# A two-layer hybrid decoder: the S5 stage's order of work, load order and setup arithmetic rearranged

## The chip, the cores and the metric

One core of a Trainium2 chip runs the whole program. The metric is device microseconds of that core for one execution; smaller is better.

## What is computed

The input is 512 tokens of 1024 features. Cut to what matters, the reference is:

```python
h = x
for layer in range(2):
    if layer == 0:
        hn = rmsnorm(h, norm_mix[0])
        h = h + s5_mixer(hn, ...)            # 64 groups of 16 channels, 64 complex states each
    else:
        k, v = shared_kv(h, norm_kv, w_kv, b_kv)
        hn = rmsnorm(h, norm_mix[1])
        h = h + swa_sink_attention(hn, k, v, w_q, b_q, sinks, w_o, b_o)
    h = h + square(relu(rmsnorm(h, norm_mlp[layer]) @ w_mlp_in[layer])) @ w_mlp_out[layer]
return rmsnorm(h, norm_final)

def s5_mixer(u, ...):
    lam_bar = exp(lam * dt)                              # complex, 64 groups x 64 states
    bu = u_group @ (((lam_bar - 1) / lam) * b)
    states = associative_scan(s[t] = lam_bar * s[t-1] + bu[t])
    y = gelu(real(states @ c) + d_skip * u)
    val, gate = split(y @ w_glu + b_glu, 2)
    return val * sigmoid(gate)
```

The change touches only the S5 mixer and what is loaded around it. The MLPs, the attention and the final norm are as they were.

## The kernel before

The five engines and the queue of transfers each have a program of their own, in the order written in the code; they meet through counting semaphores. SyncE (SP) issues every transfer in its program order and blocks at each wait.

**Setup.** VectorE computes the powers of lam_bar and the input coefficients as one chain of small operations, each waiting for the one before (`link`). ScalarE supplies exponentials, sines and, in before, the two squares of the real and imaginary part of lam. Some operands are kept in PSUM (`in_ps`), others in SBUF (`in_sb`). GpSimd (POOL) multiplies the parameters by the norm weights and clears three buffers (`p_0`, `st`, `toep`).

**Octets.** The 64 groups are worked off in eight octets, o = 0 to 7 (`NO`). A step is J = 8 tokens, so there are 64 steps. For each octet:

- VectorE: `project_mul`, `project_sum` (with POOL's `project_im`) make the projection `p_ri`; `run_states` rotates, scans and rotates back into `st`. `frame(c)` makes the phases for octets 2c and 2c+1, four times in all.
- POOL: `weights_mul`, `weights_sum` make the output weights `w_ri` (three buffers, `w_0`, `w_1`, `w_2`); `inputs` normalises the input.
- ScalarE: `copy_p`, `evacuate_v`, `evacuate_k` move data out of PSUM and into place; `frame(c)` takes sines and squares of the phases; `gelu`; `y_to_hi` copies the turned output to `hid`.
- TensorE: `fold` transposes the projection (line 1003), `lags` makes the Toeplitz kernel (lines 1032 and 1036), `sums` makes the scan's input (line 1016), `turn_y` transposes the output (line 1066), `outputs` adds the Toeplitz part (line 1047) and the state part (line 1054).
- VectorE's `y_to_lo` (line 768) subtracts the high part of the output, so that the products after it work on a pair (high, low). It waits for `y_to_hi`, and `turn_y` of the next octet waits for it, as both use one PSUM bank.
- SP: `toeplitz(o)` issues eight transfers (line 298) that place the kernel in `toep`, after `evacuate_k(o)`.

**The hand-over to the GLU.** Every weight matrix comes as panels of 128x1024 float32 (512 KB) into two slots of `raw`. POOL splits each panel into a high and a low part (`split`: lines 332, 405, 408), counted by `w_split`, and TensorE multiplies with three products for each pair of tiles. There are 164 panels. `paired(U_GLU, ...)` (lines 1078 to 1080) works on the first two panels and stands among the last octet's work in TensorE's program; it begins with a wait for `w_split` of both. In before, `w_2` lies in the memory of `h`, so that `h` is loaded when `outputs(5)` is done, behind the last Toeplitz transfers; `raw` has memory of its own and its first two panels are loaded at the start.

Of the kernel before, what the change touches and what calls it, by code (L numbers as in the profile page):

```python
# [14 lines left out]
P = 128  # L15
D = 1024
L = 512
# [66 lines left out]

SETUP_EXP, SETUP_PH, SETUP_L, SETUP_X, SETUP_MS = 4, 10, 23, 43, 47
SETUP_R8, SETUP_RSTD = 6, 10
T_DMA = 16 * J
# [8 lines left out]
def build(nc, panels, xu_d, x_d, lam_d, prm_d, dd_d, cst_d, mask_d, col_d, out_d):  # L96
    ctx = ExitStack()
    with ctx:
# [5 lines left out]


        before = ExitStack()
        w_2 = sb("w_2", [P, 2, OGP, J + 1, C], where=before)
        before.close()
        h = sb("h", [P, KT, L])
        raw = sb("raw", [P, 2, D])  # L110
# [166 lines left out]
        @block.sync  # L277
        def _(sp):
            sp.dma_start(lam[:], lam_d).then_inc(s_lam, 16)
            sp.dma_start(prm[:], prm_d).then_inc(s_prm, 16)  # L280
            sp.dma_start(cst[:], cst_d).then_inc(s_cst, 16)
            sp.dma_start(dd[:], dd_d).then_inc(s_dd, 16)
            for c in range(4):
                part = slice(2 * c * OCT, (2 * c + 2) * OCT)
                sp.dma_start(xy[:, part, :], xu_d[:, part, :]).then_inc(s_xu[c], 16)
            sp.dma_start(col[:], col_d).then_inc(s_col, 16)
            for s in range(2):
                sp.dma_start(raw[:, s, :], panels[s]).then_inc(raw_in[s], 16)

            def toeplitz(o):  # L290

                q = o % 2
                wait(sp, k_evac, 4 * o + 4)
                wait(sp, zeroed, 3)
                wait(sp, y_mm, o - 1)
                for j in range(J):
                    r = J - 1 - j
                    sp.dma_start(toep[r * C:(r + 1) * C, q, :, :, j * C:],  # L298
                                 k_out[q][:, :, :, 0:(J - j) * C]).then_inc(t_in[q], 16)

            for o in range(NO):
                toeplitz(o)

            wait(sp, y_mm, NO - 2)
            sp.dma_start(h[:], x_d).then_inc(s_h, 16)
            for u in (2, 3):
                wait(sp, w_split, u - 1)
                sp.dma_start(raw[:, u % 2, :], panels[u]).then_inc(raw_in[u % 2], 16)
            for u in range(4, 8):
                wait(sp, w_split, u - 1)  # L310
                sp.dma_start(raw[:, u % 2, :], panels[u]).then_inc(raw_in[u % 2], 16)
            wait(sp, y_lo, KT)
            sp.dma_start(mask[:], mask_d).then_inc(s_mask, 16)
            with sp.Fori(4, NU // 2) as i:
                for s in range(2):
                    sp.wait_ge(w_split, 2 * i + s - 1)
                    sp.sem_inc(passed, 1)
                    sp.dma_start(raw[:, s, :], panels[2 * i + s]).then_inc(raw_in[s], 16)
            for m in range(KT):
                wait(sp, out_t, m + 1)  # L320
                sp.dma_start(out_d[m], h[:, m, :]).then_inc(out_s, 16)
            sp.wait_ge(out_s, 16 * KT)
# [3 lines left out]
        def _(pool):  # L326
# [6 lines left out]

            nc.gpsimd.memset(gate_sb[:], 0.0)

            def weights_mul(o):
# [31 lines left out]
            tt(b_sum, PR("b_re"), PR("b_im"), add).then_inc(setup_p, 1)  # L368
            nc.gpsimd.memset(p_0[:], 0.0).then_inc(zeroed, 1)
            nc.gpsimd.memset(st[:], 0.0).then_inc(zeroed, 1)  # L370
            nc.gpsimd.memset(toep[:], 0.0).then_inc(zeroed, 1)
            wait(pool, s_dd, 16)
# [50 lines left out]
        def _(a):  # L423
# [6 lines left out]
            act_fn(mag_ps, mag_arg[:], ACT.Exp).then_inc(setup_a, 1)  # L430
            act_fn(small[:, 6], small[:, 1], ACT.Square).then_inc(setup_a, 1)
            act_fn(small[:, 7], LM("a_im"), ACT.Square).then_inc(setup_a, 1)
            a.wait_ge(setup_a, 3)
# [3 lines left out]
            act_fn(sin_l[:], ph_ps, ACT.Sin, scale=TWO_PI).then_inc(setup_a, 1)  # L437
            a.wait_ge(setup_a, 7)
            act_fn(sq_ps, cos_l[:], ACT.Square).then_inc(setup_a, 1)
# [57 lines left out]
            for o in range(NO):  # L497
# [6 lines left out]
                if o + 1 < NO:  # L504
                    evacuate_k(o + 1)
                if o > 0:
                    y_to_hi(o - 1)
                if o + 1 < 4:
                    frame(o + 1)
            gelu(NO - 1)  # L510
# [88 lines left out]
        def _(v):  # L599
# [39 lines left out]
            assert count[0] == SETUP_PH  # L639
            link(ts(in_ps(13), in_ps(2), float(J), None, mul))  # L640
            link(ts(turn8_int[:], in_ps(13), ROUND, ROUND, add, sub))
            link(tt(turn8[:], in_ps(13), turn8_int[:], sub))
            wait(v, setup_a, 5)
            link(tt(in_ps(6), in_sb(6), in_sb(7), add))
            link(nc.vector.reciprocal(in_sb(8), in_ps(6)))

            link(ts(in_ps(7), tanh_ps[:, 1], -1.0, 1.0, mul, add))
            link(nc.vector.reciprocal(in_sb(7), in_ps(7)))
            link(stt(in_sb(7), tanh_ps[:, 1], 2.0, in_sb(7), mul, mul))
            wait(v, setup_a, 9)  # L650
            link(tt(lim_ps, sin_l[:], mag_ps, mul))
# [79 lines left out]
            def run_states(o):  # L731
# [22 lines left out]
                v.wait_ge(rot, 8 * o + 8)  # L754
                wait(v, zeroed, 3)
                wait(v, y_mm, o - 1)
# [13 lines left out]
            wait(v, setup_p, 4)  # L770
            project_mul(0)
            project_sum(0)
            mean_square()
            frame(0)
# [4 lines left out]
            for o in range(1, NO):  # L779
                if o + 1 < NO:  # L780
                    project_mul(o + 1)
                    project_sum(o + 1)
                if o > 1:
                    y_to_lo(o - 2)
                run_states(o)
                if o + 1 < 4:
                    frame(o + 1)
            y_to_lo(NO - 2)
            y_to_lo(NO - 1)
# [198 lines left out]
        def _(pe):  # L988
# [32 lines left out]
            def lags(o):  # L1021
# [4 lines left out]
                if o == 0:  # L1026
                    wait(pe, setup_p, 5)
                halves = (slice(0, 64), slice(64, P))
                for g2 in range(2):
                    for ri in range(2):  # L1030
                        for half, r in enumerate(halves):
                            mm(ps[r, 2, g2 * P:(g2 + 1) * P], p_0[:, ri, 2 * half + g2].rearrange("p e c -> p (e c)"),  # L1032
                               w_ri[o % 3][:, ri, 2 * half + g2, 0:J, :].rearrange("p j c -> p (j c)"),
                               start=(ri == 0), stop=False, skip_group_check=True)
                    for r in halves:
                        last = mm(ps[r, 2, g2 * P:g2 * P + C], ident[r, r], dd[r, 0, o, g2, :], start=False, stop=True,
# [46 lines left out]

            fold(0)
            sums(0)
            lags(0)
            for o in range(NO):
                if o + 1 < NO:
                    fold(o + 1)
                    lags(o + 1)  # L1090
                    sums(o + 1)
                    if o > 0:
                        turn_y(o - 1)
                else:
                    wait(pe, v_evac, NO)
                    paired(U_GLU, 0, hid[:, 0], (y_lo, 1), range(2))
                    turn_y(o - 1)
                    paired(U_GLU, 0, hid[:, 0], (y_lo, 1), range(2, 4))
                outputs(o)
# [296 lines left out]
```

## Time and profile before

| | us |
|---|---|
| median of 3 runs | 1139.53 |
| lowest, highest | 1138.16, 1139.55 |
| the profiled execution | 1139.55 |
| its span, first to last instruction | 1137.7 |
| TensorE busy in the span | 1084.1 (95%) |
| VectorE busy | 640.1 (56%) |
| GpSimd busy | 718.9 (63%) |
| ScalarE busy | 202.7 (18%) |

The profile is of one execution. The span is shorter than the time by 1.85 us, which lie around it. TensorE's mean granted clock is 0.98 of its full speed.

### The profile page before, as it was taken

What the parts mean: (1) busy time and instruction counts of PE and PEld (TensorE: products, weight loads), DVE (VectorE), ACT (ScalarE), POOL (GpSimd) and SP (SyncE); (2) the same over time, 40 slices, a digit from 0 to 9 for tenths busy, and PEclk for the clock granted to TensorE, in tenths of its full rate; (3) what the DMA queues carried; (4) which work ended last, traced back from release to release, by engine and by line L of the source; (5) the groups of instructions that cost most, each with busy time, mean ns of one, the idle gap of its engine ahead of it and who ended that gap; (6) DMA issues with size and microseconds to landing.
All of it is one profiled execution on the core that took longest, in us unless ns stands there. A gap on an engine that the chain in (4) does not pass through costs nothing.

```text
span 1137.7 us, 16116 instructions
## 1 busy us (share of the span) xinstructions
PE 1084.1 (95%) x5720; PEld 879.7 (77%) x5720; DVE 640.1 (56%) x766; ACT 202.7 (18%) x439; POOL 718.9 (63%) x563
## 2 busy tenths in 40 slices
PE   4889999999999999999999999969999999999995
PEld 1778788788888888888788888757888888888884
DVE  7996574776316316417837876586762263164164
ACT  4763111111001001001105445111110010010000
POOL 7995977587667666667753220486766676676650
PEclk9799999999999999999999999989999999999998
DMA  4224332232222222222221110132223222222211
GB/s 184 33 33 134 130 111 92 74 111 92 93 92 93 92 93 93 99 98 89 90 81 62 38 38 1 38 111 66 101 92 98 93 99 99 93 92 93 92 56 74
DMA packets 34720, 97.91 MB, mean 86 GB/s; under 512 B 11120, under 2 KB 11504, under 8 KB 34416
## 3 DMA queue, kind: packets, MB, share of 16 engines
q1 hardware_dynamic: 34672, 97.24, 25.9%
q8 instruction: 34, 0.56, 0.2%
q14 instruction: 14, 0.11, 0.0%
HBM read 92.77 MB, written 2.10 MB: 83 GB/s over the span
## 4 chain that ended last, share of the span: by engine, by line
PE 84%; issue 4%; DVE 4%; ACT 3%; POOL 2%; DMA 2%; SPq 1%; DVEq 1%; ACTq 0%; POOLq 0%
PE ps L1114 23%; PE ps L1116 23%; PE ps L1115 23%; PE ps L1230 3%; PE ps L1207 2%; PE ps L1078 2%; PE ps L1079 2%; PE ps L1080 2%; PE ps L1219 1%; DVE act L803 1%; SPq L298 1%; DMA raw<-panels_in 1%; PE ps L1054 1%; PE ps L1016 1%; PE ps L1032 1%
## 5 line engine op out<-in xcount | busy, mean ns | idle before, releaser
L408 POOL TENSOR_TENSOR w_lo<-raw,w_hi 128x1024 fp32r<-128x1024 f32 x164 | 421.6, 2571 | 13.7
L1114 PE MATMUL ps<-hid,w_hi 128*128 128x512 f32 x736 | 294.7, 400 | 2.8 <-issue 1.9
L1116 PE MATMUL ps<-hid,w_lo 128*128 128x512 f32 x736 | 291.7, 396 | 0.0
L1115 PE MATMUL ps<-hid,w_hi 128*128 128x512 f32 x736 | 291.7, 396 | 0.0
L332 POOL TENSOR_TENSOR gate_sb<-gate_sb 128x1 f32<-128x1 f32 x164 | 42.5, 259 | 363.1 <-PE ps L1116 314.5
L1114 PE MATMUL ps<-act,w_hi 128*128 128x512 f32 x464 | 183.7, 396 | 1.2 <-DVE act L803 1.2
L1116 PE MATMUL ps<-act,w_lo 128*128 128x512 f32 x464 | 183.5, 396 | 0.0
L1115 PE MATMUL ps<-act,w_hi 128*128 128x512 f32 x464 | 183.5, 395 | 0.0
L405 POOL TENSOR_SCALAR w_hi<-raw 128x1024 fp32r<-128x1024 f32 x164 | 180.4, 1100 | 0.0
L862 DVE TENSOR_TENSOR h<-ps,h 128x512 f32 x64 | 44.2, 690 | 236.7 <-PE ps L1116 236.7
L1114 PEld LDWEIGHTS ps<-hid,w_hi 128*128 128x128 f32 x736 | 138.6, 188 | 36.9 <-issue 2.0
L1116 PEld LDWEIGHTS ps<-hid,w_lo 128*128 128x128 f32 x736 | 138.7, 188 | 33.6
L1115 PEld LDWEIGHTS ps<-hid,w_hi 128*128 128x128 f32 x736 | 138.7, 188 | 33.1
L851 DVE TENSOR_TENSOR hid<-t,hid 128x512 fp32r<-128x512 f32 x64 | 129.3, 2020 | 44.9 <-ACT hid L543 44.9
L543 ACT ACTIVATE hid<-t 128x512 fp32r<-128x512 f32 x64 | 40.7, 635 | 470.1 <-DVE t L849 470.1
L1114 PEld LDWEIGHTS ps<-act,w_hi 128*128 128x128 f32 x464 | 87.2, 188 | 22.6 <-DVE act L803 1.6
L1116 PEld LDWEIGHTS ps<-act,w_lo 128*128 128x128 f32 x464 | 87.2, 188 | 21.1
L1115 PEld LDWEIGHTS ps<-act,w_hi 128*128 128x128 f32 x464 | 87.2, 188 | 21.0
L847 DVE SCALAR_TENSOR_TENSOR t<-ps,rstd 128x512 f32<-128x512 f32 x64 | 44.2, 690 | 64.3 <-PE ps L1116 64.0
L849 DVE TENSOR_TENSOR t<-t 128x512 f32<-128x512 f32 x64 | 67.2, 1050 | 2.2
L800 DVE TENSOR_TENSOR acc<-acc,t 128x512 f32<-128x512 f32 x32 | 66.0, 2062 | 3.2
L517 ACT ACTIVATE act<-h,col x24 | 17.4, 725 | 143.2 <-DVEq L864 79.6
(209 smaller groups left out, 1084.3 us busy)
## 6 DMA issues: line engine op xcount, KB each, us to landing
raw<-panels_in SPq DMA_DIRECT2D x164, 512.0 KB, 3.2
xy<-xu_in SPq DMA_DIRECT2D x4, 512.0 KB, 7.8
h<-x_rows_in SPq DMA_DIRECT2D x1, 2048.0 KB, 9.0
out<-h SPq DMA_DIRECT2D x8, 256.0 KB, 2.1
prm<-prm_in SPq DMA_DIRECT2D x1, 1280.0 KB, 5.6
mask<-mask_in SPq DMA_DIRECT2D x1, 512.0 KB, 4.1
dd<-dd_in SPq DMA_DIRECT2D x1, 256.0 KB, 5.9
toep<-k_even SPq DMA_DIRECT2D x4, 64.0 KB, 2.3
```

Source lines behind the costliest of these rows:

```text
L332: nc.gpsimd.tensor_tensor(gate_sb[:, 0:1], gate_sb[:, 1:2], gate_sb[:, 1:2], ALU.mult)
L405: nc.gpsimd.tensor_scalar(w_hi[:, s, :], raw[:, s % 2, :], 1.0, 0.0, ALU.mult, ALU.add).then_inc(w_hi_done, 1)
L408: nc.gpsimd.tensor_tensor(w_lo[:, s, :], raw[:, s % 2, :], w_hi[:, s, :].bitcast(F32), ALU.subtract).then_inc(w_split, 1)
L543: act_fn(hid[:, par, 0, m, :], t2[:, m % 2, :], ACT.Copy).then_inc(hid_hi, 1)
L800: tt(acc[:], acc[:], t1[:], ALU.add).then_inc(sq_acc, 1)
L847: stt(t1[:], ps[:, m % 4, :], 0.0, rstd[:], ALU.max, ALU.mult).then_inc(bank_free, 1)
L849: tt(t2[:, m % 2, :], t1[:], t1[:], ALU.mult).then_inc(hid_sq, 1)
L851: tt(hid[:, par, 1, m, :], t2[:, m % 2, :], hid[:, par, 0, m, :].bitcast(F32), ALU.subtract).then_inc(hid_lo, 1)
L862: tt(tile(h, m), ps[:, s, :], tile(h, m), ALU.add).then_inc(bank_free, 1)
L1114: mm(ps[:, bank, :], w_hi[:, s, w], x[:, 0, k, :], start=(k == 0), stop=False)
L1115: mm(ps[:, bank, :], w_hi[:, s, w], x[:, 1, k, :], start=False, stop=False)
L1116: last = mm(ps[:, bank, :], w_lo[:, s, w], x[:, 0, k, :], start=False, stop=(k == KT - 1))
```

## The change

It has these parts:

1. `h` gets memory of its own and is loaded at the start; `w_2` now lies in the memory of `raw`, and the first two panels are loaded where `h` was.
2. POOL clears `st`, `toep` and `p_0`, in this order, ahead of its parameter products; `run_states` waits for the first only.
3. The two squares in the setup move from ScalarE to VectorE, as products of SBUF operands with themselves; `turn8` is computed in SBUF instead of PSUM. The semaphore counts follow.
4. ScalarE: `frame(o + 1)` stands ahead of `y_to_hi(o - 1)`. VectorE: `y_to_lo(o - 1)` at the end of iteration o, behind `run_states(o)` and `frame(o + 1)`, in place of `y_to_lo(o - 2)` ahead of `run_states(o)`; `mean_square` ahead of `project_sum(0)`.
5. TensorE: inside `lags` the products go half by half of the output partitions, each half closed by its diagonal product (line 1036), instead of alternating between the halves; `lags(0)` ahead of `sums(0)`; in the last octet `turn_y(6)` ahead of `paired(U_GLU, ..., range(4))`, which is no longer cut in two.

```diff
--- before.py
+++ after.py
@@ -82,8 +82,8 @@
 H_MLP = (KT, KT + NB_FF * KT + KT)
 H_O = KT + NB_FF * KT
 
-SETUP_EXP, SETUP_PH, SETUP_L, SETUP_X, SETUP_MS = 4, 10, 23, 43, 47
-SETUP_R8, SETUP_RSTD = 6, 10
+SETUP_EXP, SETUP_PH, SETUP_L, SETUP_X, SETUP_MS = 4, 10, 25, 45, 49
+SETUP_R8, SETUP_RSTD = 4, 8
 T_DMA = 16 * J
 
 STAT_A = (1, 3, 4, 5)
@@ -103,10 +103,10 @@
             return ctx.enter_context(nc.semaphore(name))
 
 
+        h = sb("h", [P, KT, L])
         before = ExitStack()
         w_2 = sb("w_2", [P, 2, OGP, J + 1, C], where=before)
         before.close()
-        h = sb("h", [P, KT, L])
         raw = sb("raw", [P, 2, D])
 
 
@@ -284,8 +284,7 @@
                 part = slice(2 * c * OCT, (2 * c + 2) * OCT)
                 sp.dma_start(xy[:, part, :], xu_d[:, part, :]).then_inc(s_xu[c], 16)
             sp.dma_start(col[:], col_d).then_inc(s_col, 16)
-            for s in range(2):
-                sp.dma_start(raw[:, s, :], panels[s]).then_inc(raw_in[s], 16)
+            sp.dma_start(h[:], x_d).then_inc(s_h, 16)
 
             def toeplitz(o):
 
@@ -302,7 +301,8 @@
                 toeplitz(o)
 
             wait(sp, y_mm, NO - 2)
-            sp.dma_start(h[:], x_d).then_inc(s_h, 16)
+            for s in range(2):
+                sp.dma_start(raw[:, s, :], panels[s]).then_inc(raw_in[s], 16)
             for u in (2, 3):
                 wait(sp, w_split, u - 1)
                 sp.dma_start(raw[:, u % 2, :], panels[u]).then_inc(raw_in[u % 2], 16)
@@ -332,6 +332,9 @@
                 nc.gpsimd.tensor_tensor(gate_sb[:, 0:1], gate_sb[:, 1:2], gate_sb[:, 1:2], ALU.mult)
 
             nc.gpsimd.memset(gate_sb[:], 0.0)
+            nc.gpsimd.memset(st[:], 0.0).then_inc(zeroed, 1)
+            nc.gpsimd.memset(toep[:], 0.0).then_inc(zeroed, 1)
+            nc.gpsimd.memset(p_0[:], 0.0).then_inc(zeroed, 1)
 
             def weights_mul(o):
 
@@ -366,9 +369,6 @@
             tt(PR("b_re"), PR("b_re"), PR("g"), mul).then_inc(setup_p, 1)
             pool.wait_ge(setup_p, 3)
             tt(b_sum, PR("b_re"), PR("b_im"), add).then_inc(setup_p, 1)
-            nc.gpsimd.memset(p_0[:], 0.0).then_inc(zeroed, 1)
-            nc.gpsimd.memset(st[:], 0.0).then_inc(zeroed, 1)
-            nc.gpsimd.memset(toep[:], 0.0).then_inc(zeroed, 1)
             wait(pool, s_dd, 16)
             tt(dd[:, 0], dd[:, 0], dd[:, 1], mul).then_inc(setup_p, 1)
             wait(pool, setup_v, SETUP_L)
@@ -428,14 +428,12 @@
             wait(a, setup_v, SETUP_EXP)
             act_fn(tanh_ps[:, 1], tanh_ps[:, 0], ACT.Tanh, scale=0.5).then_inc(setup_a, 1)
             act_fn(mag_ps, mag_arg[:], ACT.Exp).then_inc(setup_a, 1)
-            act_fn(small[:, 6], small[:, 1], ACT.Square).then_inc(setup_a, 1)
-            act_fn(small[:, 7], LM("a_im"), ACT.Square).then_inc(setup_a, 1)
             a.wait_ge(setup_a, 3)
             act_fn(r8[:], mag_ps[:, :, J:J + 1].rearrange("p g a -> p (g a)"), ACT.Copy).then_inc(setup_a, 1)
             wait(a, setup_v, SETUP_PH)
             act_fn(cos_l[:], ph_ps, ACT.Sin, scale=PI_).then_inc(setup_a, 1)
             act_fn(sin_l[:], ph_ps, ACT.Sin, scale=TWO_PI).then_inc(setup_a, 1)
-            a.wait_ge(setup_a, 7)
+            a.wait_ge(setup_a, 5)
             act_fn(sq_ps, cos_l[:], ACT.Square).then_inc(setup_a, 1)
 
             for o in range(NO):
@@ -503,10 +501,10 @@
                     evacuate_v(o + 1)
                 if o + 1 < NO:
                     evacuate_k(o + 1)
+                if o + 1 < 4:
+                    frame(o + 1)
                 if o > 0:
                     y_to_hi(o - 1)
-                if o + 1 < 4:
-                    frame(o + 1)
             gelu(NO - 1)
             y_to_hi(NO - 1)
 
@@ -637,17 +635,19 @@
             link(ts(ph_turn[:], ph_ps, ROUND, ROUND, add, sub))
             link(tt(ph_ps, ph_ps, ph_turn[:], sub))
             assert count[0] == SETUP_PH
-            link(ts(in_ps(13), in_ps(2), float(J), None, mul))
-            link(ts(turn8_int[:], in_ps(13), ROUND, ROUND, add, sub))
-            link(tt(turn8[:], in_ps(13), turn8_int[:], sub))
-            wait(v, setup_a, 5)
-            link(tt(in_ps(6), in_sb(6), in_sb(7), add))
+            link(ts(turn8[:], in_ps(2), float(J), None, mul))
+            link(ts(turn8_int[:], turn8[:], ROUND, ROUND, add, sub))
+            link(tt(turn8[:], turn8[:], turn8_int[:], sub))
+            link(tt(in_ps(6), re, re, mul))
+            link(tt(in_sb(7), im, im, mul))
+            link(tt(in_ps(6), in_ps(6), in_sb(7), add))
             link(nc.vector.reciprocal(in_sb(8), in_ps(6)))
+            wait(v, setup_a, 3)
 
             link(ts(in_ps(7), tanh_ps[:, 1], -1.0, 1.0, mul, add))
             link(nc.vector.reciprocal(in_sb(7), in_ps(7)))
             link(stt(in_sb(7), tanh_ps[:, 1], 2.0, in_sb(7), mul, mul))
-            wait(v, setup_a, 9)
+            wait(v, setup_a, 7)
             link(tt(lim_ps, sin_l[:], mag_ps, mul))
             link(ts(cos_l[:], sq_ps, -2.0, 1.0, mul, add))
             link(tt(l_re[:], cos_l[:], mag_ps, mul))
@@ -752,7 +752,7 @@
                 tt(turn, b, sin, mul).then_inc(rot, 1)
                 tt(b, b, cos, mul).then_inc(rot, 1)
                 v.wait_ge(rot, 8 * o + 8)
-                wait(v, zeroed, 3)
+                wait(v, zeroed, 1)
                 wait(v, y_mm, o - 1)
 
                 def pairs(t):
@@ -769,8 +769,8 @@
 
             wait(v, setup_p, 4)
             project_mul(0)
+            mean_square()
             project_sum(0)
-            mean_square()
             frame(0)
             project_mul(1)
             project_sum(1)
@@ -780,12 +780,10 @@
                 if o + 1 < NO:
                     project_mul(o + 1)
                     project_sum(o + 1)
-                if o > 1:
-                    y_to_lo(o - 2)
                 run_states(o)
                 if o + 1 < 4:
                     frame(o + 1)
-            y_to_lo(NO - 2)
+                y_to_lo(o - 1)
             y_to_lo(NO - 1)
 
             def tile(t, m):
@@ -1025,14 +1023,13 @@
                 wait(pe, k_evac, 4 * o)
                 if o == 0:
                     wait(pe, setup_p, 5)
-                halves = (slice(0, 64), slice(64, P))
                 for g2 in range(2):
-                    for ri in range(2):
-                        for half, r in enumerate(halves):
+                    for half in range(2):
+                        r = slice(64 * half, 64 * half + 64)
+                        for ri in range(2):
                             mm(ps[r, 2, g2 * P:(g2 + 1) * P], p_0[:, ri, 2 * half + g2].rearrange("p e c -> p (e c)"),
                                w_ri[o % 3][:, ri, 2 * half + g2, 0:J, :].rearrange("p j c -> p (j c)"),
                                start=(ri == 0), stop=False, skip_group_check=True)
-                    for r in halves:
                         last = mm(ps[r, 2, g2 * P:g2 * P + C], ident[r, r], dd[r, 0, o, g2, :], start=False, stop=True,
                                   skip_group_check=True)
                 last.then_inc(k_mm, 1)
@@ -1082,20 +1079,18 @@
                             last.then_inc(unit_done, 1)
 
             fold(0)
+            lags(0)
             sums(0)
-            lags(0)
             for o in range(NO):
                 if o + 1 < NO:
                     fold(o + 1)
                     lags(o + 1)
                     sums(o + 1)
-                    if o > 0:
-                        turn_y(o - 1)
-                else:
+                if o > 0:
+                    turn_y(o - 1)
+                if o == NO - 1:
                     wait(pe, v_evac, NO)
-                    paired(U_GLU, 0, hid[:, 0], (y_lo, 1), range(2))
-                    turn_y(o - 1)
-                    paired(U_GLU, 0, hid[:, 0], (y_lo, 1), range(2, 4))
+                    paired(U_GLU, 0, hid[:, 0], (y_lo, 1), range(4))
                 outputs(o)
             paired(U_GLU, 0, hid[:, 0], (y_lo, 1), range(4, 6))
             turn_y(NO - 1)
```

## Rows read from the trace of the kernel before

**Rows 1.** Windows: stretch, its length, busy (count) of PE, PEld, DVE, ACT, POOL; clock; DMA; GB/s.

```profile
118.20:500.00 381.80, 381.79 (x1635) 307.09 (x1636) 191.12 (x160) 36.71 (x52) 267.55 (x207) 1.00 0.29 97
```

**Rows 2.** Windows: the eight octets, same columns.

```profile
31.40:102.30 70.90, 63.31 (x1030) 53.94 (x1026) 68.17 (x119) 44.02 (x84) 65.22 (x53) 0.90 0.23 39
```

**Rows 3.** Timeline, octets 3 and 6: start, length, engine, line [idle before <-releaser].

```profile
63.65 0.68 DVE L768 TENSOR_TENSOR hid<-ps,hid 128x512 fp32r<-128x512 f32 x1
...
87.89 0.70 DVE L692 TENSOR_TENSOR ps<-prm,ps 128x512 f32<-128x512 f32 x1
...
90.41 0.68 DVE L768 TENSOR_TENSOR hid<-ps,hid 128x512 fp32r<-128x512 f32 x1
...
90.55 1.09 PE L1003 MATMUL ps<-cst,p_ri 128*128 128x128 f32 x8
...
91.01 0.68 DVE L741 TENSOR_TENSOR rs<-ps,sink_ 128x512 f32<-128x512 f32 x1
...
91.57 0.66 PE L1032 MATMUL ps<-w,p 128*64 128x128 f32 x8
...
92.16 0.20 PEld L1036 LDWEIGHTS ps<-dd,cst 64*64 64x64 f32 x4 [0.17 <-issue]
...
93.19 1.15 PE L1016 MATMUL ps<-xy,v_ri 128*64 128x64 f32 x32
...
94.27 1.15 PE L1066 MATMUL ps<-cst,y_k 64*64 64x64 f32 x32
...
95.47 0.60 ACT L491 ACTIVATE hid<-ps 128x512 fp32r<-128x512 f32 x1 [0.58 <-PE ps L1066]
...
96.44 1.61 PEld L1054 LDWEIGHTS ps<-w,st 64*64 64x64 f32 x30 [0.24 <-DVE st L762]
```

**Rows 4.** Timeline: last Toeplitz transfers, panel loads and first GLU products.

```profile
94.91 3.57 SPq L298 DMA_DIRECT2D toep<-k_odd  x5
...
98.34 0.50 PE L1078 MATMUL ps<-hid,w_hi 128*128 128x512 f32 x1
...
100.45 0.59 SPq L305 DMA_DIRECT2D h<-x_rows_in  x1
...
101.08 0.91 SPq L308 DMA_DIRECT2D raw<-panels_in  x2
...
110.89 0.19 POOL L332 TENSOR_TENSOR gate_sb<-gate_sb 128x1 f32<-128x1 f32 x1 [13.55 <-DMA raw<-panels_in]
...
118.21 0.50 PE L1078 MATMUL ps<-hid,w_hi 128*128 128x512 f32 x1 [2.65 <-POOL w_lo L408]
```

**Rows 5.** The page, part 6: KB of one transfer, us from issue to landing.

```profile
raw<-panels_in SPq DMA_DIRECT2D x164, 512.0 KB, 3.2
```

**Rows 6.** Timeline: setup, VectorE and GpSimd.

```profile
6.88 1.26 POOL L364 TENSOR_TENSOR c_sum<-prm 128x512 f32<-128x512 f32 x1 [6.04 <-DMA prm<-prm_in]
...
7.03 1.17 DVE L644 TENSOR_TENSOR ps<-small 128x32 f32<-128x32 f32 x1
...
23.06 0.69 DVE L708 TENSOR_TENSOR p_ri<-ps,k_both 128x512 f32<-128x512 f32 x1 [3.17 <-POOL k_im L351]
```

**Rows 7.** Chain of waits: start, length, one float32 matmul of 512 columns (two instructions).

```profile
208.07 0.86 PE ps L1128 x2
```

**Rows 8.** Timeline: a sine frame on VectorE and ScalarE.

```profile
49.18 0.69 DVE L729 TENSOR_TENSOR t<-ps,rstd 128x512 f32<-128x512 f32 x1
...
51.21 1.28 ACT L454 ACT_TABLE_LOAD   x1
...
54.35 0.63 ACT L459 ACTIVATE cosk<-cosk 128x512 f32<-128x512 f32 x1
```

**Rows 9.** Windows of TensorE alone: length, busy (count), granted clock, DMA, GB/s.

```profile
28.00:29.00 1.00, 1.00 (x24) 0.50 0.00 0
...
584.00:585.00 1.00, 1.00 (x5) 0.61 0.00 0
...
587.00:588.00 1.00, 1.00 (x5) 0.68 0.93 352
```

## The prediction

> **What bounds the kernel now.** I read the shares of busy time first, then the windows of the stages, then the timeline of one octet and of the hand-over, and last the chain of waits. From 118.2 us on TensorE never waits up to 500 us [rows 1], and most of the rest is like that; the change touches none of it. So a delay of the first panels' products goes into the total one for one, and the question is only when they run. In the octets the engine without slack is VectorE: 68.2 of 70.9 us busy, against 63.3 of TensorE and 65.2 of GpSimd [rows 2]. One octet of it, without a frame, is `project` 2.5 us (87.89 to 90.41), `y_to_lo` 0.6, `run_states` 5.4 (91.01 to 96.4): 8.5 us; the three cycles from 63.65 to 90.41 took 8.9 each, and TensorE waits for VectorE both ahead of `fold` and in `outputs` [rows 3]. At the hand-over both panels are split long before TensorE asks at 98.34; later it stands 2.65 us for the second pair, which lay behind `h` in the queue [rows 4].
>
> **Start.** In before, VectorE stands 3.17 us ahead of `project_sum(0)` for GpSimd [rows 6]. GpSimd's share of this goes: its clears move into the 6.04 us in which it waits for its parameters (if that cover were gone they would cost their own few microseconds). But VectorE's part grows. The sum of squares with two SBUF inputs took 1.17 us instead of some 0.2: it was given at 7.03, under GpSimd's operation of 6.88 to 8.14 [rows 6]. After the change there are two such products in its place, one behind the other, and GpSimd's next operation starts when the first is through. I take 1.2 us for the second wait (bounds 0 and 1.2; the two squares off ScalarE save nothing, as that engine is idle there). `mean_square`, now ahead of `project_sum(0)`, takes about 1.5 us more of the 3.17. So `fold(0)` comes only some 0.2 us sooner (bounds 0.2 later, 1.4 sooner).
>
> The Trainium skill, "SBUF — State Buffer", section "SBUF: two separate sides", says that a VectorE operation with two SBUF inputs and a GpSimd operation that reads SBUF take a shared pair of ports by turns, each for its whole length, so that the loser stands still. The 1.17 us of [rows 6] agree. By it the second product waits a whole operation; without it `fold(0)` would be 1.2 us sooner, and the total up to that much less.
>
> **The order inside lags.** Now it takes 1.62 us (91.57 to 93.19), in two equal parts: four products of 128 columns in 0.59, then the diagonals in 0.22. A change of tile shape costs 0.17 us of "issue" [rows 3]. A float32 product of 512 columns takes 0.86 us [rows 7], so one of 128 columns 0.215. Four in 0.59 less 0.17 are 0.105 each: they overlap in pairs, because neighbours go to different halves of the array. After the change neighbours go to the same half. If they then no longer overlap, a half takes 2 x 0.215 + 0.17 + 0.22 = 0.82, four of them 3.25 us: twice as long. If the overlap stayed, the two further changes of shape in each part alone would give 4 x (0.21 + 0.17 + 0.22) = 2.4. I take 3.25, since the time of a lone product is the nearest row; the bounds are 1.62 and 3.3.
>
> The Trainium skill, "TensorEngine Tiling (Array Packing)", section "Key Properties", says that different tiles can work in parallel and that a change of tiling mode drains the array. The 0.105 against 0.215 and the 0.17 us agree; the drains alone would give the 2.4.
>
> `lags(0)` now runs ahead of `sums(0)`. TensorE was at half speed (1.2 of 2.4 GHz) at 28 to 29 us [rows 9], so I take 5.3 us for it (3.25 to 6.5). `project_sum(0)` began at 23.06 and takes 1.3 us [rows 6], so `fold(0)` begins at 24.2 instead of 24.4. The input of the first scan is ready at 24.2 + 2.0 (`fold`) + 5.3 + 1.5 (`sums`, 1.08 at full speed) = 33.0 where VectorE began at 31.4 [rows 2]: **+1.5** (-0.3 to +2.5).
>
> **y_to_lo behind the frame.** This is the largest term of the octets. In before, VectorE finishes the phases of frame(2) (49.9) and goes on at once; ScalarE takes the sines when it has time [rows 8]. After the change VectorE must do `y_to_lo(0)` before `project_mul(3)`. It waits for `y_to_hi(0)`, which on ScalarE stands behind the whole frame, which waits for VectorE's phases. So VectorE stands for the sines and squares, 2.5 us (52.5 to 55.0 [rows 8]), `y_to_hi` 0.6 and a switch, and then works 0.6: 3.8 us. The table load of 1.28 us comes late as well, since `evacuate_k(2)` ends only with the longer `lags(2)` (about 51.2, as the phases do): +1.3 in octet 1, about +0.9 in octet 2. Both times all queued on VectorE waits, then `fold`, then everything of TensorE. Octet 1: 3.8 + 1.3 - 0.1 = **+5.0**. Octet 2: 3.8 + 0.9 - 0.6 (the `y_to_lo` that before did at another place) = **+4.1**. TensorE could hide none of it, as it waits for the projection.
>
> **A closed ring in octets 3 to 5.** `y_to_lo(o-1)` now waits for `turn_y(o-1)`, which stands behind `fold`, `lags` and `sums` of the projection just made. Cycle: `fold` 1.02, `lags` 3.25, `sums` 1.08, `turn_y` 1.08, `y_to_hi` 0.72, `y_to_lo` 0.65, `project` 2.52 [rows 3] = 10.3 us against 8.9. Three of them are **+4.2** (with 1.62 for `lags` the ring is 8.7, and VectorE would stay the bound: 0). TensorE now stands over 4 us ahead of two folds. A stretch at half speed after a shorter stop later in the kernel lost 0.4 + 0.5 + 0.5 + 0.3 = 1.7 us [rows 9]. I count one in the ring: **+1.7** (0 to 10).
>
> **To the last Toeplitz transfer.** `fold(7)`, `lags(7)`, `evacuate_k(7)`: `lags` **+1.6**. So the first of the last eight transfers is issued at 94.9 + 1.5 + 5.0 + 4.1 + 4.2 + 1.7 + 1.6 = 113.0, and the queue is free for the next at 100.45 + 18.1 = 118.55 [rows 4].
>
> **The panels.** They now start there. One panel lands in 3.2 us [rows 5], and two splits took 7.3 (110.89 to 118.2) [rows 4]; the second panel lands under the first split. TensorE may start the GLU at 118.55 + 3.2 + 7.3 = 129.05; before, 98.34. It has done `outputs(6)` and `turn_y(6)` by 118 to 119 and stands some 10 us. Queued behind are `outputs(7)` and all the rest. What is left up to the second pair: 118.2 - 98.3 - 2.65 (the wait, which goes: the panels are in time by then) - 1.1 (`turn_y(6)`, now ahead) = 16.15, and one more stretch at half speed, 1.7. So 146.9 instead of 118.2: **+28.7**. That `h` is loaded early saves only those 2.65 us. Against the profiled execution of 1139.55, which is the median, I get 1168.2, rounded down for the half-speed term, which is the least sure: **1167.5 us**.
>
> **Rivals.**
> - *lags keeps 1.62 us* (neighbours don't matter). Start -2, table late -0.9, ring -4.2, end -1.6: 1159. For it: nothing but that the columns are the same. Against: 0.105 us per product against 0.215. Chance 0.18.
> - *The panels aren't on the path*, because they land and are split under `turn_y` and `outputs`. Then GLU starts at about 118.5 and +18 is left: 1157. Against: SP issues in order and these loads stand behind `toeplitz(7)`. Chance 0.05.
> - *The clock stays at 1.2 GHz* through the ring, because TensorE stops about 1 us in every cycle. `fold` to `turn_y` is 6.4 us; at half speed nearly 5 more, three times, less the 1.7 counted: 1180. For it: half speed at 28 us. Against: stops as short as ahead of the second pair (2.65) may pass without. Chance 0.12.
> - *The other side: the start decides.* If GpSimd, 92% busy, and not VectorE paced the octets, its clears out of the way would bring all of them forward by up to 3 us; with the 2.65 at the second pair, 1134. It decides only if `w_split` reaches 2 before `turn_y(6)` is done, which needs 10.5 us that aren't there. Chance 0.02.
> - *No effect:* everything lies under other work, 1139.5. Against: rows 2. Chance 0.01.
>
> **The numbers.** The forecast itself has the remaining 0.62; its own range is 1162 to 1174 (start +-1.5, half speed 0 to +5 beyond what I count, `lags` at 2.4). The range that should hold 8 in 10 takes in the first rival and stops short of the clock's: 1157 to 1177. A measurement here tells 0.2% (2.3 us) from no change. Faster 0.02, same 0.01, slower 0.97.
>
> **What would show it.** TensorE without work for about 10 us ahead of line 1078, waiting for line 408, and the panels issued right behind the last Toeplitz transfer. `lags` of about 3.2 us. VectorE's line 768 waiting 3 us or more for ScalarE's line 491 twice, behind frames 2 and 3, and then about 1.8 us in each octet. The 2.65 us ahead of the second pair gone. Everything from there on the same but for the shift. I am wrong if the octets end less than 12 us later, if the first panel lands before the last Toeplitz transfer is issued, or if something behind the GLU makes time good.

## The result, and the profile after

The change makes the kernel slower: 1170.78 us median (1169.51 to 1172.63) against 1139.54. The ratio is 1.0279, with a 95% interval of 1.0261 to 1.0297: +31.8 us (29.7 to 33.8). The forecast was 1167.5, and its range, 1157 to 1177, holds the time. The profiled execution took 1168.52 us, its span is 1166.7; it is the fastest of the five, and 29.0 us above the profiled one of before.

The windows of the octets and of what follows the hand-over, columns as in [rows 2]:

```profile
36.60:122.40 85.80, 72.02 (x1008) 60.05 (x1008) 68.56 (x120) 42.90 (x79) 53.30 (x43) 0.90 0.19 30
...
149.20:530.00 380.80, 380.80 (x1632) 306.29 (x1631) 191.08 (x160) 38.68 (x54) 267.12 (x206) 1.00 0.29 95
```

The octets now take 85.8 us where they took 70.9 [rows 2]. VectorE's work is the same (68.6 against 68.2 us), but it now stands for 17 us; GpSimd's share falls from 92% to 62%, in part because its first two splits (7.2 us) now lie behind the octets. No engine is full any more: they wait for each other in turn. Behind the hand-over TensorE has no gap, as in [rows 1]. So the loss has to be found ahead of the second pair of panels, which TensorE begins at 149.14 instead of 118.21: 30.9 us. From there to the end of the span it is 1017.6 us, 1019.5 before. Of these 1.9 us, 1.7 are the clock: before had a stretch at half speed from 584 to 588 [rows 9], behind a stop of 1.86 us. In the profile after, the stop at the same place, 1.85 us, was passed without it:

```profile
615.00:616.00 1.00, 1.00 (x6) 1.00 0.00 0
```

The program is the same there, so I take this for a difference between two executions and not for a gain of the change.

One octet, the timeline that answers to [rows 3]:

```profile
106.05 0.69 DVE L768 TENSOR_TENSOR hid<-ps,hid 128x512 fp32r<-128x512 f32 x1 [1.88 <-ACT hid L489]
...
106.66 0.69 DVE L692 TENSOR_TENSOR ps<-prm,ps 128x512 f32<-128x512 f32 x1
...
109.31 1.09 PE L1001 MATMUL ps<-cst,p_ri 128*128 128x128 f32 x8 [1.02 <-DVE p_ri L709]
...
110.33 0.65 PE L1030 MATMUL ps<-w,p 128*64 128x128 f32 x4
...
110.91 0.19 PEld L1033 LDWEIGHTS ps<-dd,cst 64*64 64x64 f32 x2 [0.17 <-issue]
...
111.13 0.65 PE L1030 MATMUL ps<-w,p 128*64 128x128 f32 x4
...
113.52 1.15 PE L1014 MATMUL ps<-xy,v_ri 128*64 128x64 f32 x32
...
114.60 1.15 PE L1063 MATMUL ps<-cst,y_k 64*64 64x64 f32 x32
...
115.80 0.60 ACT L489 ACTIVATE hid<-ps 128x512 fp32r<-128x512 f32 x1 [0.59 <-PE ps L1063]
...
116.42 0.69 DVE L768 TENSOR_TENSOR hid<-ps,hid 128x512 fp32r<-128x512 f32 x1 [1.87 <-ACT hid L489]
```

`lags` goes from 110.33 to 113.52: 3.19 us for 1.62. Four groups (0.59 to the diagonals, 0.21 for these) stand where two stood, although each has half the products. VectorE is done with its states and waits 1.87 us for ScalarE's line 489, each time; TensorE then waits 1.02 us for the projection. That is the closed ring: 10.37 us from one line 768 to the next (106.05 to 116.42).

The hand-over, which answers to [rows 4]:

```profile
115.23 5.45 SPq L297 DMA_DIRECT2D toep<-k_odd  x8
...
120.72 1.07 SPq L305 DMA_DIRECT2D raw<-panels_in  x2
...
124.80 0.19 POOL L332 TENSOR_TENSOR gate_sb<-gate_sb 128x1 f32<-128x1 f32 x1 [22.71 <-DMA raw<-panels_in]
...
129.66 2.34 POOL L408 TENSOR_TENSOR w_lo<-raw,w_hi 128x1024 fp32r<-128x1024 f32 x1
...
132.10 0.76 PE L1075 MATMUL ps<-hid,w_hi 128*128 128x512 f32 x1 [11.59 <-issue]
...
149.14 0.40 PE L1075 MATMUL ps<-hid,w_hi 128*128 128x512 f32 x1
```

The last Toeplitz transfers begin at 115.23, not 94.91; the panels behind them are issued at 120.72, split from 124.80 to 132.1, and TensorE stands 11.59 us. The profile calls this wait "issue", but what TensorE waits for ahead of line 1075 is the second split (line 408), which ended at 132.0. The 2.65 us ahead of the second pair are gone.

The setup in the timeline, as in [rows 6]:

```profile
2.95 1.03 DVE L624 TENSOR_SCALAR small<-lam 128x32 f32<-128x32 f32 x1 [1.00 <-DMA lam<-lam_in]
...
6.90 1.26 POOL L367 TENSOR_TENSOR c_sum<-prm 128x512 f32<-128x512 f32 x1 [2.95 <-DMA prm<-prm_in]
...
7.39 0.82 DVE L639 TENSOR_SCALAR turn_int<-turn 128x32 f32<-128x32 f32 x1
...
8.24 1.20 DVE L640 TENSOR_TENSOR turn<-turn,turn_int 128x32 f32<-128x32 f32 x1
...
9.47 1.20 DVE L641 TENSOR_TENSOR ps<-small 128x32 f32<-128x32 f32 x1
...
10.71 1.30 DVE L642 TENSOR_TENSOR small<-lam 128x32 f32<-128x32 f32 x1
...
25.82 0.69 DVE L708 TENSOR_TENSOR p_ri<-ps,k_both 128x512 f32<-128x512 f32 x1
```

Five small operations of VectorE, of a kind that takes 0.2 us where nothing stands in the way, take 0.8 to 1.3, four of them under GpSimd's products, one under its clears.

The first scan, before and after:

```profile
31.45 0.69 DVE L741 TENSOR_TENSOR rs<-ps,sink_ 128x512 f32<-128x512 f32 x1 [0.79 <-ACT cosk L459]
...
36.62 0.69 DVE L741 TENSOR_TENSOR rs<-ps,sink_ 128x512 f32<-128x512 f32 x1 [4.48 <-PE ps L1014]
```

It begins 5.2 us later. Before, VectorE stood 0.79 us for the cosines; now it stands 4.48 us for `sums(0)`, which TensorE does behind `lags(0)` at half speed.

Frames 2 and 3 in the timeline, as in [rows 8]:

```profile
52.87 1.28 ACT L452 ACT_TABLE_LOAD   x1
...
54.33 0.69 DVE L729 TENSOR_TENSOR t<-ps,rstd 128x512 f32<-128x512 f32 x1
...
57.55 0.60 ACT L489 ACTIVATE hid<-ps 128x512 fp32r<-128x512 f32 x1
...
58.18 0.69 DVE L768 TENSOR_TENSOR hid<-ps,hid 128x512 fp32r<-128x512 f32 x1 [3.16 <-ACT hid L489]
...
69.09 0.69 DVE L729 TENSOR_TENSOR t<-ps,rstd 128x512 f32<-128x512 f32 x1
...
70.51 1.28 ACT L452 ACT_TABLE_LOAD   x1
...
74.93 0.69 DVE L768 TENSOR_TENSOR hid<-ps,hid 128x512 fp32r<-128x512 f32 x1 [5.14 <-ACT hid L489]
```

Behind frame 2 VectorE waits 3.16 us for ScalarE, behind frame 3 5.14 us, because there the table load (70.51) began only after `lags` at half speed.

TensorE's windows, as in [rows 9], in octet 2 (while `lags(3)` runs) and behind the hand-over:

```profile
65.00:66.00 1.00, 1.00 (x6) 0.50 0.00 0
...
133.00:134.00 1.00, 1.00 (x4) 0.50 0.92 299
...
135.00:136.00 1.00, 1.00 (x5) 1.00 0.07 16
```

The granted clock is half (1.2 GHz) in the first two and full (2.4 GHz) in the last.

### The profile page after: what moved, and what is told of

Its sections match the earlier page's. It is cut to its first block, busy times and chain, and to the rows that moved or that the text cites. A ratio compares the mean times of both kernels' runs of the same rounds, so it can differ in the third digit from the quotient of the medians.

```text
span 1166.7 us, 16116 instructions
## 1 busy us (share of the span) xinstructions
PE 1099.0 (94%) x5720; PEld 890.4 (76%) x5720; DVE 644.6 (55%) x768; ACT 202.8 (17%) x437; POOL 719.5 (62%) x563
## 4 chain that ended last, share of the span: by engine, by line
PE 84%; DVE 7%; issue 6%; ACT 2%; DVEq 1%; DMA 0%; ACTq 0%
PE ps L1109 22%; PE ps L1110 22%; PE ps L1111 22%; PE ps L1225 2%; PE ps L1075 2%; PE ps L1077 2%; PE ps L1076 2%; PE ps L1202 2%; PE ps L1030 2%; PE ps L1214 1%; DVE act L801 1%; PE ps L1001 1%; PE ps L1063 1%; PE ps L1014 1%; PE ps L1033 1%
```

## The experiments

I give the median and the time of the second pair in the profile. The profile is of one execution only, and executions of one kernel differ by 2 us and more; where the two disagree, the median tells the price and the profile where it arises. All ratios are to the kernel before.

### Each part alone

**p_lags**: the order inside `lags`, nothing else.

```diff
-                    for ri in range(2):
-                        for half, r in enumerate(halves):
+                    for half in range(2):
+                        r = slice(64 * half, 64 * half + 64)
+                        for ri in range(2):
```

> The kernel before with only the order inside lags changed. Theory: products that neighbour in the same half don't overlap, lags goes from 1.62 to 3.2 us, TensorE's octet from 7.7 to 9.3 us, so that TensorE takes VectorE's (8.9) place as the bound, and the last octet pays 1.6 in full: +5 to +9 us. Rival (only the further changes of tile shape cost, 0.8 us per octet, and VectorE hides them): +0.5 to +2.

1147.68 us, 1.0072 (1.0053 to 1.0092), +8.2 us; second pair at 125.96, 7.8 later. The theory holds, the rival of the drains alone falls. The cycle is 9.3 us, as expected (85.86 to 95.15). VectorE's `y_to_lo` in octet 6:

```profile
95.15 0.69 DVE L768 TENSOR_TENSOR hid<-ps,hid 128x512 fp32r<-128x512 f32 x1 [0.31 <-ACT hid L491]
```

VectorE waits 0.31 us here, where it had waited nothing [rows 3]: TensorE has become the slower of the two.

**p_order**: `frame` ahead of `y_to_hi` on ScalarE, `y_to_lo` at the iteration's end on VectorE.

```diff
-                if o > 1:
-                    y_to_lo(o - 2)
                 run_states(o)
                 if o + 1 < 4:
                     frame(o + 1)
-            y_to_lo(NO - 2)
+                y_to_lo(o - 1)
```

> The kernel before with only frame ahead of y_to_hi on ScalarE and y_to_lo at the end of the iteration on VectorE. Theory: VectorE stands about 3.2 us twice behind the frames and moves one y_to_lo ahead; with lags at 1.62 the ring is 8.7 us, under VectorE's 8.9, so it costs little: +6 to +9 us. Rival (the ring, not the frames, is what costs): under +3 us here, as lags is short.

1148.57 us, 1.0073 (1.0049 to 1.0098), +8.3 us; second pair at 126.84, 8.6 later. VectorE's last operation of frame 2, and the wait behind it:

```profile
49.47 0.69 DVE L729 TENSOR_TENSOR t<-ps,rstd 128x512 f32<-128x512 f32 x1
...
54.00 0.69 DVE L768 TENSOR_TENSOR hid<-ps,hid 128x512 fp32r<-128x512 f32 x1 [3.84 <-ACT hid L491]
```

It waits 3.84 and (octet 2) 3.16 us behind the frames, then 1.82, 0.31, 0 and 0.31: the frames, not the ring, are what costs while `lags` is short.

**p_frame_only**: ScalarE's part of that alone.

> The kernel before with only ScalarE's frame ahead of y_to_hi; VectorE's order untouched. Theory: VectorE stands behind the frames only because it must do y_to_lo before the next projection; in the old order y_to_lo comes one project_mul and project_sum (2.5 us) later and for the octet before, so at most a few tenths are waited: 0 to +2 us. Rival (ScalarE's order alone makes the 8 us of both orders): +6 or more.

1141.82 us, 1.0024 (1.0014 to 1.0033), +2.7 us; the second pair only 0.35 us later in the profile. The wait behind frame 2:

```profile
53.66 0.69 DVE L768 TENSOR_TENSOR hid<-ps,hid 128x512 fp32r<-128x512 f32 x1 [1.09 <-ACT hid L491]
```

It is 1.09 us instead of 3.84, as `y_to_lo` stands behind the projection. So ScalarE's order costs little by itself; that VectorE needs the result ahead of its next projection makes it dear. The 2.7 us of the median lie above the expected range (0 to 2). The profiled execution is the fastest of ten (1139.55 to 1143.96), so where the other 2 us arise isn't shown.

**p_loads**: `h` at the start in memory of its own, `w_2` over `raw`, the panels where `h` was, and `turn_y(6)` ahead of the GLU's products.

```diff
+            sp.dma_start(h[:], x_d).then_inc(s_h, 16)
...
             wait(sp, y_mm, NO - 2)
-            sp.dma_start(h[:], x_d).then_inc(s_h, 16)
+            for s in range(2):
+                sp.dma_start(raw[:, s, :], panels[s]).then_inc(raw_in[s], 16)
```

> The kernel before with only h loaded at the start, the first two panels behind the last Toeplitz transfers, and turn_y(6) ahead of the GLU products. Theory: panels land at about 104.5, both are split at 112, TensorE begins there instead of at 98.3 and has 16 us left to the second pair, without the wait of 2.65: +10 to +12.5 us with a stretch at half speed. Rival (the panels are hidden, and the shorter queue for the second pair counts): -2.6 us.

1148.76 us, 1.0082 (1.0061 to 1.0103), +9.3 us; second pair at 129.20, 11.0 later. The octets are as before (the last projection within 0.5 us), so all of it is this stop and the half-speed clock, which fell during it (at 103) and held until 116:

```profile
111.08 0.77 PE L1078 MATMUL ps<-hid,w_hi 128*128 128x512 f32 x1 [11.28 <-issue]
```

The rival, that the panels are hidden, falls. The median is 0.7 us under the expected range, whose lower end the interval includes.

**p_setup**: squares on VectorE, `turn8` in SBUF, early clears.

> The kernel before with only the setup arithmetic (squares on VectorE, turn8 in SBUF) and the early clears. Theory: VectorE's chain is 4 us longer by waits under GpSimd, of which 3.17 us were idle before project_sum(0), while GpSimd's own clears are gone: +0.5 to +2 us. Rival (the 4 us add up in full): +4. Second rival (the early clears win): -1 or less.

1139.43 us, 1.0005 (0.999 to 1.002): nothing that can be measured. `project_sum(0)` is 0.9 us later (24.00 for 23.06), `project_sum(7)` 0.1, the second pair 0.2. VectorE's chain is 4 us longer and its 3.17 us of idle time take it up.

**p_clears**: the clears alone, the arithmetic as before.

```diff
             nc.gpsimd.memset(gate_sb[:], 0.0)
+            nc.gpsimd.memset(st[:], 0.0).then_inc(zeroed, 1)
+            nc.gpsimd.memset(toep[:], 0.0).then_inc(zeroed, 1)
+            nc.gpsimd.memset(p_0[:], 0.0).then_inc(zeroed, 1)
```

> The kernel before with only the three clears at the start of GpSimd's program. Theory: GpSimd's k_im comes 3 us sooner, VectorE's first operations wait up to 1 us for a clear, and as VectorE paces the octets the start's gain reaches the end: -1.5 to -3 us. Rival (TensorE's half speed or a later wait eats it, as in the run with only the setup undone): 0 to -0.5.

1137.01 us, 0.9979 (0.997 to 0.9988), -2.4 us; second pair 3.3 us sooner. The start of the two engines, and `project_sum(0)`:

```profile
2.93 0.59 DVE L626 TENSOR_SCALAR small<-lam 128x32 f32<-128x32 f32 x1 [0.98 <-DMA lam<-lam_in]
...
3.42 0.56 POOL L337 MEMSET p<- 128x512 f32 x1
...
3.56 0.20 DVE L628 TENSOR_TENSOR ps<-small 128x32 f32<-128x32 f32 x1
...
20.11 0.69 DVE L708 TENSOR_TENSOR p_ri<-ps,k_both 128x512 f32<-128x512 f32 x1
```

It begins at 20.11 instead of 23.06 [rows 6], and all of it reaches the hand-over. The octets themselves take as long as before: from `project_sum(0)` to `project_sum(7)` it is 66.2 us in both. So this part of the change is a gain, and beside the new arithmetic it is lost: p_setup, which has both, gains nothing.

The parts alone add up to 8.2 + 8.3 + 9.3 + 0.6 = 26.4 us (27.5 by the second pair: 7.8 + 8.6 + 11.0 + 0.2); the whole is 31.8 (30.9). By the profiles 3.4 us come from their meeting; the 5.4 of the medians agree, but are hardly more than the errors of five medians together.

Most of this arises at the start, where two pieces of the change lie in none of the four parts: `lags(0)` ahead of `sums(0)`, and `mean_square` ahead of `project_sum(0)`. `project_sum(2)` is 5.1 us late in the whole and 1.6 in the four parts together (0.25 + 0.28 + 0.95 + 0.14). Up to the last projection it is 18.8 against 13.1. The 2.2 us that come in between may be the longer `lags` inside the closed ring and ahead of the table load; no run separates them.

### The whole change without one part

The profiles of the next three runs start 1.3 us sooner than that of the changed kernel (`project_sum(0)` at 24.55 for 25.82), though their edits don't touch the setup. VectorE's first operation waited for two of GpSimd's clears instead of three and ended at 3.52 instead of 3.98; so line 639 ran at 6.92, just ahead of GpSimd's first product (6.93 to 6.95), and not at 7.39, under it (6.90). Up to 1.3 us of what these profiles gain can be this.

**u_lags**

> The changed kernel with the order inside lags as before. Theory: lags back to 1.62 us, the ring from 10.4 to 8.8, and at half speed in octets 0 and 2 twice the gain: -9 to -12 us against the changed kernel, so +19 to +22 against before. Rival (only drains): -3 to -4.

1161.69 us, 1.0191 (1.0174 to 1.0208): 10.0 us less than the whole. Second pair at 141.35, 7.8 sooner.

**u_order**

> The changed kernel with frame, y_to_hi and y_to_lo in the order of before. Theory: the two stops behind the frames (3.2 and 5.1 us) and the closed ring go, TensorE's own 9.3 us per octet becomes the pace: -9 to -13 us against the changed kernel, +18 to +22 against before. Rival (lags sets the pace whatever the order): -3 or less.

1159.10 us, 1.0178 (1.0161 to 1.0196): 11.5 us less, as the theory has it and against its rival. Second pair at 138.61, 10.5 sooner; the cycle is 9.3 us (85.86 to 95.15).

The first scan in u_lags and in u_order, whose starts are alike up to `project_sum(0)`:

```profile
32.74 0.69 DVE L741 TENSOR_TENSOR rs<-ps,sink_ 128x512 f32<-128x512 f32 x1 [1.88 <-ACT cosk L457]
...
35.35 0.69 DVE L741 TENSOR_TENSOR rs<-ps,sink_ 128x512 f32<-128x512 f32 x1 [4.48 <-PE ps L1016]
```

Both have `lags(0)` ahead of `sums(0)`. With the short `lags` the scan waits for ScalarE, with the long one for TensorE, and begins 2.6 us later. So the new place of `lags(0)` costs only together with the new order inside it; that place alone was never undone.

**u_loads**

> The changed kernel with h and the first panels loaded as before, turn_y(6) and the GLU products in the old order. Theory: the 11.6 us stop of TensorE ahead of the GLU goes, the wait at the second pair comes back and grows: -9 to -12 us against the changed kernel. Rival (the octets' end sets it anyway): -2 or less.

1162.34 us, 1.0203 (1.0180 to 1.0227): 8.7 us less by the medians, within their error of what was expected; second pair at 138.22, 10.9 sooner. The last projection is where it was (108.02 for 107.97), so the 10.9 arise at the hand-over.

**u_setup** (the clears go back too; `mean_square` and `lags(0)` stay ahead)

> The changed kernel with setup arithmetic and clears as before; mean_square and lags(0) stay ahead. Theory: project_sum(0) comes 2.8 us sooner and all is shifted by it: -2.5 to -3.5 us against the changed kernel. Rival (the delay is absorbed by half-speed lags(0) or later waits): 0 to -1.

1168.57 us, 1.0245 (1.0227 to 1.0262): the ratio is 3.9 us better, with intervals that just touch. The profile doesn't show the gain at the hand-over: `project_sum(0)` begins 2.7 us sooner (23.12), the second pair at 149.86, 0.7 us later. The first scan is even 5.2 us sooner (31.46) and `project_sum(4)` still 5.1, but `project_sum(5)` only 0.9. What took it back is one more stretch at half speed, in octet 3: VectorE's wait there is 6.01 us where the change has 1.87. A last 1.4 us went behind the hand-over, where half speed held until 137.8 instead of 134.9. VectorE in the timeline:

```profile
84.36 0.69 DVE L768 TENSOR_TENSOR hid<-ps,hid 128x512 fp32r<-128x512 f32 x1 [6.01 <-ACT hid L491]
```

and TensorE's window, clock at 0.50:

```profile
76.00:77.00 1.00, 1.00 (x6) 0.50 0.00 0
```

So in this ring a gain at the start may be lost to the clock, in some executions at least. This experiment doesn't decide between its two theories.

### Two versions that are faster than both

**i_h_behind**: the kernel before, with `h` issued behind panels 2 and 3.

```diff
-            sp.dma_start(h[:], x_d).then_inc(s_h, 16)
             for u in (2, 3):
                 wait(sp, w_split, u - 1)
                 sp.dma_start(raw[:, u % 2, :], panels[u]).then_inc(raw_in[u % 2], 16)
+            sp.dma_start(h[:], x_d).then_inc(s_h, 16)
```

> The kernel before with h's transfer issued behind panels 2 and 3 instead of ahead of them. Theory: the 2.65 us wait of TensorE at the second pair goes, h still lands before its first use: -2.5 us. Rival (the wait only moves to h, or to GpSimd's splits): 0.

1134.36 us, 0.9957 (0.9943 to 0.9971), -4.9 us. Second pair at 115.41, 2.8 sooner, which is the wait of [rows 4]. The transfers, and the first split behind them:

```profile
100.42 1.00 SPq L307 DMA_DIRECT2D raw<-panels_in  x2
...
101.47 0.43 SPq L308 DMA_DIRECT2D h<-x_rows_in  x1
...
104.51 0.19 POOL L332 TENSOR_TENSOR gate_sb<-gate_sb 128x1 f32<-128x1 f32 x1 [7.04 <-DMA raw<-panels_in]
```

The panel is there at 104.5 instead of 110.9. The profiled execution took 1136.35 us, 3.2 less than that of before, so the 2.8 are nearly all of it. The other 2 us of the median are the distance to the three executions at 1134.1 to 1134.4, which have no profile. This one has a stretch at half speed at 581 to 584, such as cost 1.7 us in [rows 9]; that the faster ones are without it is likely, not shown.

**i_three**: this, the early clears and `mean_square` ahead of `project_sum(0)`.

> The kernel before with the early clears, mean_square ahead of project_sum(0) and h behind panels 2 and 3. Theory: both gains add: -4 to -6 us. Rival (only the panels' order counts): -2.5 us.

1134.49 us, 0.9954 (0.9940 to 0.9968), -5.2 us, no more than i_h_behind. The number lies in the expected range, but not for the reason given: the gains don't add. `mean_square` waited until 20.99 us for TensorE's sums:

```profile
20.99 0.69 DVE L713 TENSOR_REDUCE rstd_u<-ps 128x64 f32<-128x512 f32 x1 [1.73 <-PE ps L994]
```

It pushed `project_sum(0)` back to 23.18: moved ahead, it ate what the clears gave. The early clears with `h` behind the panels and `mean_square` in its old place were not run.

## Why the prediction came out right, term by term

- **The path** (VectorE's chain, the last Toeplitz transfers, panels, splits, the GLU's first products, and from there one for one): right. p_loads shows the last part by itself.
- **Start, +1.5: mis-sized.** The first scan began at 36.62 instead of 31.45: +5.2. I counted two waits under GpSimd's products where before had one. There were four, because `turn8` in SBUF makes two more operations wait (0.82 and 1.20), which I had put at nothing without a reason, and the first operation waited for the clears (1.03). `project_sum(0)` came 2.8 us later instead of 0.2 sooner, which is 3.0 of the error; in u_lags, u_order and u_loads, with the same setup, it came 1.5 later (24.55). `lags(0)` at half speed took 5.5 us (5.3 expected), `sums(0)` 2.0 (1.5). That VectorE would stand for `sums(0)` was right.
- **Octet 1, +5.0:** +3.7 (project 3 is 8.8 us late, project 2 was 5.1). The table load was hidden: 52.87 to 54.15, ahead of the phases at 55.02. The 3.8 us for the chain itself were right (55.02 to 58.79).
- **Octet 2, +4.1:** +5.6. The half-speed stretch that I had put into the ring came here; `evacuate_k(3)` ended late and the table load with it.
- **Ring, 10.3 us per cycle:** 10.37. Three cycles +4.4 (4.2 expected), without the +1.7 for a stretch at half speed there.
- **lags 3.25:** 3.19. **The last octet, +1.6:** +1.6.
- **A panel in 3.2 us:** 4.1, right behind the last Toeplitz transfers. **Two splits 7.3:** 7.3.
- **From the GLU's start to the second pair, 16.15 + 1.7:** 17.04. Half speed held to about 134.9 and cost some 1.3.

The errors are +3.7, -1.3, +1.5, -1.5, +0.9 and -0.8: 2.5 us together, but 9.7 without their signs. So the path and the prices of the long terms were right, and that the sum came as near as it did was in good part luck. The same holds for the profile's 1168.52 against the 1168.2 of the sum: the 2.2 us too few up to the second pair met the 1.9 that the clock gave back behind it.

One reading was wrong and did no harm: the panels were not split "long before" TensorE asked at 98.34. GpSimd's second split (line 408) ran from 94.98 to 97.34, so only 1.0 us was to spare; had the change shortened the octets by more than that, GpSimd would have held the GLU back.

The rivals: `lags` at 1.62 us fell (p_lags, u_lags); the hidden panels fell (p_loads); GpSimd as the pace of the octets fell, since in before its part of the last projection (line 351) was done at 82.7, 6.5 us ahead of `project_sum(7)`, though the clears by themselves did bring every octet forward, as this rival had it (p_clears, 3.3 us at the second pair); the clock through the whole ring did not happen in the profiled execution, though u_setup shows one more stretch of it. That early loading of `h` saves 2.65 us was right, and i_h_behind shows that it was to be had without moving the panels.

## What to carry to other kernels

Look at which engine has no idle time in a stage, and then at what a moved operation makes *that* engine wait for: the same reordering cost 2.7 us on ScalarE alone and 8.3 with VectorE's. A transfer that is moved behind a serial chain (issue, landing, two splits) costs the whole chain if the first user stands right behind it. Where one large load stands ahead of a small one that is needed first, changing the two is worth trying before anything else.

## What the runs showed of the hardware

- Neighbouring float32 products into different halves of the output partitions overlap: 0.105 us each against some 0.2 when the neighbours go to the same half. With the changes of tile shape, `lags` took 3.19 us for 1.62, and at half speed 5.47.
- A `tensor_scalar` of VectorE from SBUF to SBUF waited for a GpSimd clear (0.59 to 1.11 us for 0.18), but a product with two SBUF inputs did not: in p_clears line 628 took 0.20 us at 3.56, under the clear of 3.42 to 3.98, while under GpSimd's products such an operation took 1.2 to 1.3. The Trainium skill, "SBUF — State Buffer", section "SBUF: two separate sides", makes this difference: two SBUF inputs meet only a GpSimd operation that reads SBUF, an operation in a two-port mode meets any. Both numbers agree with it, if the `tensor_scalar` ran in such a mode, which the trace doesn't say.
- TensorE's granted clock fell to 0.50 (1.2 GHz) between 124 and 125, in the middle of a stop of 11.6 us, and stayed there to about 134.9; a product of 512 columns took 0.43 us instead of 0.23. It was at half speed through `lags(0)` and `lags(3)` behind stops of 6.8 and 5.1 us, and in octets 3 to 6, with stops of 1.0 to 2.2 us, it stayed at 2.4 GHz.
- The length of a stop alone doesn't tell whether the clock falls. The kernel before was at half speed at 59 to 62 us with two stops of only 1.1 us ahead of it. At the second pair it stayed full behind 2.65 us, and in p_lags it fell behind 2.15; at 584 in before it fell behind 1.86 us, and at 615 in after it stayed behind 1.85. The first of these, in before:

```profile
59.00:60.00 1.00, 1.00 (x24) 0.50 0.00 0
```
